# Eight more expert projections ahead of and between the spreading of the gates, with the residual stream kept in DRAM meanwhile

**Profiler page.** The page is one execution under the profiler, slowest core; times in us unless marked ns, Lnnn a source line. Parts: engine busy times, 40 slices in busy tenths (PEclk is TensorE's granted clock), DMA queues, the critical chain, the costliest instruction groups (busy, mean ns, idle before and its releaser), DMA issues.

```text
span 4694.4 us, 51635 instructions
## 1 busy us (share of the span) xinstructions
PE 4352.6 (93%) x20942; PEld 3394.9 (72%) x20942; DVE 2494.8 (53%) x4276; ACT 1489.2 (32%) x2521; POOL 1861.9 (40%) x1021
## 2 busy tenths in 40 slices
PE   7878999997779999999999989988999989989998
PEld 3667755476667888888888876666888867656886
DVE  3675755459868666665444342654433450264434
ACT  3212311034863222222222232653222231353222
POOL 2244423135955444444444433003322336335443
PEclk9998999998889999999999989998999999998999
DMA  5200300331355545545443320001212212102331
GB/s 212 85 31 2 118 32 27 125 102 53 135 193 188 171 161 170 166 162 173 168 159 114 127 77 21 19 1 54 68 59 63 68 36 67 37 1 72 99 91 53
DMA packets 170761, 441.32 MB, mean 94 GB/s; under 512 B 12219, under 2 KB 78971, under 8 KB 167580
## 3 DMA queue, kind: packets, MB, share of 16 engines
q1 hardware_dynamic: 168060, 422.61, 26.7%
q0 software_dynamic: 2464, 15.41, 0.8%
HBM read 402.32 MB, written 35.65 MB: 93 GB/s over the span
## 4 chain that ended last, share of the span: by engine, by line
PE 70%; DVE 5%; POOL 4%; ACT 2%; issue 2%; DMA 0%; POOLq 0%; ACTq 0%; DVEq 0%
PE psum L256 20%; PE psum L255 19%; PE psum L254 19%; PE psum L260 11%; POOL o L1688 2%; PE psum L355 1%; DVE o L1582 1%; POOL Pe L2560 1%; POOL Pd L2562 1%; DVE o L1584 0%; DVE ci L1533 0%; DVE ci L1525 0%; POOL o L1693 0%; DVE oh L1547 0%; DVE best L1529 0%
## 5 line engine op out<-in xcount | busy, mean ns | idle before, releaser
L244 POOL TENSOR_TENSOR pair<-raw_ring,pair 128x1024 fp32r<-128x1024 f32 x502 | 1246.0, 2496 | 2047.4 <-ACT pair L236 1995.1
L236 ACT CAST pair<-raw_ring 128x1024 fp32r<-128x1024 f32 x502 | 509.7, 1045 | 357.4 <-PE psum L256 315.4
L1759 DVE SCALAR_TENSOR_TENSOR h<-psum,mods,h 128x512 f32<-128x512 f32 x512 | 370.5, 747 | 170.5 <-PE psum L256 167.5
L254 PE MATMUL psum<-pfh,pair 128*128 128x512 f32 x1152 | 450.8, 391 | 9.7 <-POOL pair L244 5.4
L256 PE MATMUL psum<-pfh,pair 128*128 128x512 f32 x1152 | 455.3, 395 | 0.0
L255 PE MATMUL psum<-pfl,pair 128*128 128x512 f32 x1152 | 452.9, 393 | 0.0
L254 PE MATMUL psum<-Ah,pair 128*128 128x512 f32 x1024 | 400.0, 391 | 9.8 <-DVE h L1759 4.8
L256 PE MATMUL psum<-Ah,pair 128*128 128x512 f32 x1024 | 405.2, 396 | 0.0
L255 PE MATMUL psum<-Al,pair 128*128 128x512 f32 x1024 | 403.5, 394 | 0.0
L254 PE MATMUL psum<-ffh,pair 128*128 128x512 f32 (+1 forms) x1056 | 377.8, 358 | 26.8 <-ACT rstd L1941 19.3
L255 PE MATMUL psum<-ffl,pair 128*128 128x512 f32 (+1 forms) x1056 | 377.1, 357 | 0.0
(11 more groups left out here) (616 smaller groups left out, 8962.3 us busy)
## 6 DMA issues: line engine op xcount, KB each, us to landing
raw_ring<-wmod SPq DMA_DIRECT2D x144, 512.0 KB, 4.7
raw_ring<-peeru SPq DMA_DIRECT2D x128, 512.0 KB, 4.3
raw_ring<-peerv SPq DMA_DIRECT2D x128, 512.0 KB, 3.7
gates<-stage SPq DMA_DIRECT2D x16, 2048.0 KB, 6.3
Gb<-gates SPq DMA_DIRECT2D x32, 1024.0 KB, 9.2
raw_ring<-win SPq DMA_DIRECT2D x48, 512.0 KB, 4.3
raw_ring<-wgate SPq DMA_DIRECT2D x44, 512.0 KB, 3.5
raw_ring<-wup SPq DMA_DIRECT2D x44, 512.0 KB, 3.6
```

What stands on the lines that cost most here:

```text
L236: ac.e.copy(self.pair(t)[0], k.R.of(t)).then_inc(*k.A.up("hi", t))
L244: po.e.tensor_tensor(lo, k.R.of(t), hi.bitcast(F), ALU.subtract).then_inc(*k.G.up("lo", t))
L254: e.matmul(out, w[0], x[0], start=first, stop=False, skip_group_check=True)
L1759: e.scalar_tensor_tensor(out=h[:, j, :], in0=B.of(("down", gi, j)), scalar=m[:, 40 + j, 0:1], in1=h[:, j, :], op0=ALU.mult, op1=ALU.add).t ...
```

**Old kernel.**

| | us |
|---|---|
| median of 3 runs (4692.39 to 4697.64) | 4694.58 |
| the profiled execution | 4696.16 |
| its span | 4694.4 |
| TensorE busy (93% of the span) | 4352.6 |
| VectorE busy (53%) | 2494.8 |
| GpSimd busy (40%) | 1861.9 |
| ScalarE busy (32%) | 1489.2 |

**Computes.**

```python
def peer(h, wq, subkeys, u_tab, v_tab):
    ...
        q = (hb @ wq).reshape(PEER_BLOCK, PEER_HEADS, 2, PEER_DKEY // 2)
        s = jnp.einsum('thsd,snd->thsn', q, subkeys).astype(jnp.float32)
        s1, i1 = lax.top_k(s[:, :, 0], PEER_TOPK)
        s2, i2 = lax.top_k(s[:, :, 1], PEER_TOPK)
        cand = (s1[..., :, None] + s2[..., None, :]).reshape(PEER_BLOCK, PEER_HEADS, PEER_TOPK * PEER_TOPK)
        sc, ci = lax.top_k(cand, PEER_TOPK)
        e1 = jnp.take_along_axis(i1, ci // PEER_TOPK, axis=-1)
        e2 = jnp.take_along_axis(i2, ci % PEER_TOPK, axis=-1)
        idx = e1 * PEER_KEYS + e2
        gate = jax.nn.softmax(sc, axis=-1).astype(hb.dtype)
        u_sel = u_tab[idx]
        v_sel = v_tab[idx]
        act = jax.nn.gelu(jnp.einsum('td,thkd->thk', hb, u_sel), approximate=False) * gate
        return jnp.einsum('thk,thkd->td', act, v_sel)
```

**Patch.**

- Eight U tiles in place of six are projected before the spreading (`FIRST`), and six more between its units (`BESIDE`: after units 2, 18, 34, 50, 66 and 82), so that 14 are done when the expert stage begins; three follow there (`AHEAD`).
- The outputs of the added tiles need room: the residual stream is written to DRAM after the norm (`hkeep`) and read back, into the place of two of the eight weight slots (`hlate`), when the gates are in DRAM. The expert groups use the six others.
- The modulation weights start 16 tiles later (`MODS`).
- `o1` of every sixteenth unit and of more than half of the last 32 is made by VectorE in four fused operations; GpSimd and ScalarE make the others.
- In the second block's layer norms the banks of the inverse roots (`"rb"`) are 6 and 7, those of the means, and the first projections after them take banks 0 to 5.
- Some buffers and waits of the next stage follow from the new place of the stream.

```diff
-NO, EARLY = 4, 6
+NO, FIRST, EARLY, AHEAD = 4, 8, 14, 17
+BESIDE = {2 + 16 * (n - FIRST): n for n in range(FIRST, EARLY)}
...
-    k.gl0 = [m.take("gl0", 512) for _ in range(EARLY)]
+    k.gl0 = [m.take("gl0", 512) for _ in range(6)]
     k.stage = [m.take("stage", 4096) for _ in range(2)]
+    m.at = k.base + 8192
+    k.gl0 += [m.take("gl0", 512) for _ in range(8)]
+    m.at = 53184 - 6 * 1024 - 2048 * 7
+    k.hlate = v3(m.take("hlate", 4096), 512)
...
-    for n in range(EARLY):
+    for n in range(FIRST):
         project(k, pe, ("U", n), k.px, SEG1)
...
         if u % 32 == 24 and tt < 3:
             choose(tt + 1)
+        if u in BESIDE:
+            project_in(k, pe, ("U", BESIDE[u]), k.px, SEG1, None, SIX)
...
     if u >= 96:
-        return "gates" if u % 3 == 2 else "pool"
+        return ("fused", "vector", "vector", "scalar", "fused", "vector", "vector")[u % 7]
     i = u % 32 - u % 32 // 16
-    return "pool" if u % 16 == 15 else "scalar" if 13 * i % 30 < 13 else "fused"
+    return "vector" if u % 16 == 15 else "scalar" if 13 * i % 30 < 13 else "fused"
...
-        if own_o1(u) in ("pool", "gates"):
-            e.tensor_tensor(v3(k.o1[n], 128), *marks(k, u, 0), ALU.is_equal).then_inc(*V.up("keys", u))
+        if own_o1(u) == "vector":
+            for i in range(4):
+                q = 4 * u + i
+                e.tensor_scalar(k.o1[n][:, 128 * i:128 * i + 128], S["iota"], k.EG[0][:, q:q + 1], k.EG[2][:, q:q + 1], ALU.is_equal,
+                                ALU.mult).then_inc(*V.up("o1", u, i))
...
     for u in range(128):
+        if u in BESIDE:
+            W.hi(ac, ("U", BESIDE[u]))
         gates(u)
         if u > 1:
             spread(u - 2)
+        if u - 3 in BESIDE:
+            gelu(BESIDE[u - 3])
...
+    e.dma_start(k.d["hkeep"], k.h).then_inc(*k.hkeep.up())
...
     for u in range(128):
         n = u % NO
+        if u in BESIDE:
+            W.lo(po, ("U", BESIDE[u]))
...
-        if own_o1(u) == "pool":
-            po.wait_ge(V.at("keys", u))
-            x = v3(k.o1[n], 128)
-            e.tensor_tensor(x, x, bc(k.EG[2][:, 4 * u:4 * u + 4], 2, [128, 4, 128]), ALU.mult).then_inc(*G.up("o1", u))
...
-NG, AHEAD = 64, 9
+NG, MODS = 64, 16
...
     def down(gi):
+        dv.wait_ge(k.hkeep.at(2))
...
-            if t < 98:
-                mods(t)
+            if 0 <= t - MODS < 98:
+                mods(t - MODS)
...
+    po.wait_ge(k.stl[0].at(8), k.stl[1].at(8))
+    e.dma_start(k.hlate, k.d["hkeep"]).then_inc(*k.hkeep.up())
...
-    tensor_along(k, pe, key, segs, SIX)
+    tensor_along(k, pe, key, segs, (6, 7))
...
-                project_abreast(k, pe, [("gate", i, j), ("up", i, j)], fx, segs, lambda q: second_made(k, key, q))
+                project_abreast(k, pe, [("gate", i, j), ("up", i, j)], fx, segs, lambda q: second_made(k, key, q), SIX)
...
-    project_abreast(k, pe, [("dqk", j) for j in range(2)], fx, SEG1, lambda q: second_made(k, "od", q))
+    project_abreast(k, pe, [("dqk", j) for j in range(2)], fx, SEG1, lambda q: second_made(k, "od", q), SIX)
...
-        t += [(("U", n), d["peeru"][n], 1024, min(5, 131 - n), 8, 0) for n in ups(gi)]
-        slots = 7 if gi < 3 else 8 if gi < 63 else 3
+        t += [(("U", n), d["peeru"][n], 1024, min(5, 131 - n), (0, 1, 2, 3, 4, 7), 0) for n in ups(gi)]
+        slots = (0, 1, 2, 3, 4) if gi < 3 else (0, 1, 2, 3, 4, 7) if gi < 63 else 3
...
-    R.load(sp, ("U", AHEAD - 1))
+    R.load(sp, ("U", FIRST + 7))
     for ch in range(16):
         sp.wait_ge(A.at("sp", 8 * ch + 7))
         e.dma_start(gd[ch], k.stage[ch % 2]).then_inc(*k.stl[ch % 2].up())
+        if ch == 0:
+            R.load(sp, ("U", AHEAD - 1))
```

More of the change, by code:

```diff
@@ L213, in __init__ @@
             while due < len(tiles) and due <= i + lead:
-                s = min(range(n), key=lambda s: age[s])
+                s = min(range(n) if isinstance(n, int) else n, key=lambda s: age[s])
                 if age[s] >= i - back:
@@ L1437, in tensor_route @@
             o = slice(128 * i2, 128 * i2 + 128)
-            pe.wait_ge(G.at("o1", u) if own_o1(u) == "pool" else (G if own_o1(u) == "fused" else A).at("o1", u, i2))
+            pe.wait_ge({"fused": G, "vector": V, "scalar": A}[own_o1(u)].at("o1", u, i2))
             i = mm(e, bank[:, o], k.o2[n][:, o], k.o1[n][:, o])
@@ L1448, in own_o1, with marks @@
     if u >= 96:
-        return "gates" if u % 3 == 2 else "pool"
+        return ("fused", "vector", "vector", "scalar", "fused", "vector", "vector")[u % 7]
     i = u % 32 - u % 32 // 16
-    return "pool" if u % 16 == 15 else "scalar" if 13 * i % 30 < 13 else "fused"
-def marks(k, u, which):
-    at = 128 * which + 4 * u % 128
+    return "vector" if u % 16 == 15 else "scalar" if 13 * i % 30 < 13 else "fused"
+def marks(k, u):
+    at = 128 + 4 * u % 128
     return k.sq["iota"].unsqueeze(1).to_broadcast([128, 4, 128]), bc(k.B.of(("eg", u // 32))[:, at:at + 4], 2, [128, 4, 128])
@@ L1581, in vector_route @@
         dv.wait_ge(P.at("sp", u - NO) if u >= NO else None)
-        e.tensor_tensor(v3(k.o2[n], 128), *marks(k, u, 1), ALU.is_equal).then_inc(*V.up("o2", u))
-        if own_o1(u) in ("pool", "gates"):
-            e.tensor_tensor(v3(k.o1[n], 128), *marks(k, u, 0), ALU.is_equal).then_inc(*V.up("keys", u))
+        e.tensor_tensor(v3(k.o2[n], 128), *marks(k, u), ALU.is_equal).then_inc(*V.up("o2", u))
+        if own_o1(u) == "vector":
[3 more added lines that the diff above has]
+                                ALU.mult).then_inc(*V.up("o1", u, i))
         if u % 32 == 31:
@@ L1621, in scalar_route, with gelu @@
     A.name("end", "top")
-    for n in range(EARLY):
-        W.hi(ac, ("U", n))
-        ac.wait_ge(P.at(("U", n), 0))
+    def gelu(n):
+        ac.wait_ge(P.at(("U", n), 0), k.hkeep.at() if n > 5 else None)
         e.activation(k.gl0[n], B.of((("U", n), 0)), AF.Gelu).then_inc(*A.up("gelu", n))
         B.over((("U", n), 0), A.now())
+    for n in range(FIRST):
+        W.hi(ac, ("U", n))
+        gelu(n)
     everyone(k, ac, "top")
@@ L1643, in gates @@
                 e.activation(o[i], o[i], AF.Relu, scale=k.EG[3][:, q + i:q + i + 1], bias=k.EG[2][:, q + i:q + i + 1]).then_inc(*A.up("o1", u, i))
[L1644 to L1647, removed]
     def spread(u):
@@ L1744, in vector_experts @@
     dv.wait_ge(k.stl[0].at(8), k.stl[1].at(8))
-    h, m = k.h, k.mod1
+    h, m = k.hlate, k.mod1
     def up(n):
@@ L1801, in scalar_experts @@
     everyone(k, ac, "route")
-    for i in range(2):
-        ac.wait_ge(k.crow[1 + i].at())
-        e.activation(k.cb2[i], k.cb2[i], AF.Silu).then_inc(*A.up("crow2", i))
     def up(n):
@@ L1827, in scalar_experts @@
                 rounded(n)
+        for i in range(2 if gi == 4 else 0):
+            ac.wait_ge(k.crow[1 + i].at())
+            e.activation(k.cb2[i], k.cb2[i], AF.Silu).then_inc(*A.up("crow2", i))
+        ac.wait_ge(V.at("act", 5) if gi == 3 else None)
         for n in (2 * gi, 2 * gi + 1):
@@ L1833, in scalar_experts @@
         ac.wait_ge(V.at("h2", 63, j), k.G.at("sq3", max(j - 4, 1)) if j > 3 else None)
-        e.square(k.fsq[j % 4], k.h[:, j, :]).then_inc(*A.up("sq3", j))
+        e.square(k.fsq[j % 4], k.hlate[:, j, :]).then_inc(*A.up("sq3", j))
     scalar_column(k, ac, "n3", 4)
@@ L2602, in lay_even @@
     f.P = [m.take("P", 768) for _ in range(3)]
-    f.aff = [Vm1[:, 768 * i:768 * i + 768] for i in range(4)]
+    f.aff = [f.qs[:, i, :] for i in range(4)]
     f.PT = [m.take("PT", 768) for _ in range(2)] + [f.rope[:, 1024:1792]]
@@ L2643, in lay_even @@
     f.four = f.P[1:3] + f.PT[0:2]
-    f.behind = [min(7, max(j, (at_in + 768 * (j + 1) - k.base - 8193) // 512)) for j in range(8)]
 def tensor_rms(k, pe, key, n, sq, mean):
@@ L2764, in latents @@
     def latents(j):
-        e.scalar_tensor_tensor(out=k.X[:, j, 0:512], in0=k.h[:, j, :], scalar=k.vec["final_norm"][:, j:j + 1], in1=B.of(("n3", "rb", 0)),
+        e.scalar_tensor_tensor(out=k.X[:, j, 0:512], in0=k.hlate[:, j, :], scalar=k.vec["final_norm"][:, j:j + 1], in1=B.of(("n3", "rb", 0)),
                                op0=ALU.mult, op1=ALU.mult).then_inc(*V.up("X0", j))
@@ L2821, in scalar_even @@
     for j in range(8):
-        ac.wait_ge(V.at("X0", f.behind[j]))
+        ac.wait_ge(V.at("X0", j))
         for s, (a, b) in enumerate(SEG2):
@@ L2875, in pool_even @@
         e.tensor_tensor(f.fl[j], f.aff[j % 4], f.fh[j].bitcast(F), ALU.subtract).then_inc(*G.up("ev", "f", j))
+    po.wait_ge(k.V.at("X0", 7))
     e.dma_start(f.rope, k.d["rope"]).then_inc(*k.ropel.up())
@@ L3339, in load_order @@
             use(("U", n))
-        for t in (2 * gi, 2 * gi + 1):
+        for t in (2 * gi - MODS, 2 * gi + 1 - MODS):
             i, j = (0, t) if t < 49 else (1, t - 49)
-            if t < 98 and j < 48:
+            if 0 <= t < 98 and j < 48:
                 raw(("wmod2", i, j), d["wmod2"][48 * i + j])
@@ L3424, in sync_program @@
         if t > 0:
-            due = W.when[("U", t + 1)] if t + 1 >= AHEAD else ()
```

(9 more changed lines are left out.)

**Effect.** Run time stayed within half a per cent, down by 0.46%.

The changed kernel takes 4673.55 us (median of 5 runs, 4668.10 to 4676.74) against 4694.58 us: ratio 0.9954, 95% interval 0.9942 to 0.9967, so 21 us faster. The profiled execution has a span of 4668.7 us, 25.7 us under that of before.

A forecast was written before the change was run, and what follows sets the result against it. The prediction took TensorE to bound the expert stage, but not the stretch between routing and experts. Its terms, -75 + 3 + 20 - 13 = -65 us, gave 4,630 us, between 4,604 and 4,662.

The forecast's parts named there:

- A projection's length, 9.4 us: Expert stage: each tile's projection is 24 matmuls of about 391 ns; taking eight out saves 75 us.
- Two tiles ahead of the spreading, about 3 us late: Before the spreading: two projections, 18.8 us of work, go into 16.9 us of TensorE idle time.
- Six tiles between units, 20 us: First 96 units: six projections, 56 us, go into 54.6 us of TensorE idle time; spreading grows by 20 us.
- The splits as roughly paid by the six units moved to VectorE: Spreading: GpSimd's six added splits of 2.5 us roughly equal what the six units moved to VectorE take off it.
- The last 32 units level within 3 us: End of the spreading, 38 us before: the new division of work comes out level within 3 us.
- The reload of the residual stream from DRAM at no cost: After the spreading: the reload meets a busy DMA but replaces transfers of modulation weights, so it costs nothing.
- Banks of their own for the inverse roots, 13 us: Later norm: a 19.3 us wait for the copy becomes a first-operand start, 6.6 us elsewhere; 13 us saved.
- Six weight slots in place of eight: Expert groups: strongest way to a slower time, starving the stage by 1 us per 64 groups; slower given 0.03.
- The slower time that was priced for it, about 4,746 us: Whole kernel: 1 us for each of 64 expert groups, with a spreading that grows by 75 us.

**Why the prediction was wrong.**

The direction was right, the time was not: 4,630 us (4,604 to 4,662) was forecast, 4673.55 measured. In the profiled executions the kernel became 25.7 us shorter in place of 65. Of the 39.3 us between them, 26.9 are in the expert groups, which fell by 48.1 us and not by 75, and 13.6 in the spreading, which grew by 33.6 us (34.4 and -0.8) and not by 20.

- **A projection's length, 9.4 us: wrong, and the largest miss.** It was 24 times the mean length of a matmul, 391 ns. Matmuls overlap; in the expert groups, once TensorE is busy without a gap, one starts each 0.228 us. So a projection is 5.5 us by the window, and moving six tiles back into the groups lengthened them by 32.1 us, 5.35 each. Eight tiles are worth about 43 us there, not 75. A window of the kernel before had the figure: 439 matmuls in 100 us. The groups fell by 5 us more than that, which was not isolated.
- **Two tiles ahead of the spreading, about 3 us late: the number held, by luck.** The forecast put 18.8 us of work into 16.9 us of TensorE's idle time. At 5.5 us each the two fitted: TensorE's wait for VectorE's choice of experts fell from 14.7 to 6.9 us and did not vanish. The stretch grew by 3.3 us because two VectorE instructions of that choice, which ran beside GpSimd's splits of the two added tiles, took 4.51 and 1.18 us where they had taken 2.29 and 0.22.
- **Six tiles between units, 20 us: wrong.** Taken by themselves they lengthened the first 96 units by 43.7 us (191.2 to 234.9), 7.3 each. TensorE's idle time was taken for room. But it was idle because GpSimd, busy 98%, sets the pace there. The four buffers were to carry GpSimd on for about 8 us of a hold; they carried it on for 4.3 to 5.7, as it was at work on the first or second unit ahead when the hold began, and then it stood still for 3.4 to 4.4 us in each hold of 7.1 to 7.5 us, at a granted clock near 0.75. With each projection cut to 3 of its 24 matmuls the stretch takes 203.9 us; with GpSimd's split cut as well 193.8. So the hold costs 31.0 us and the split 10.1. With two projections between units and six buffers of each kind in place of four, GpSimd waits 3.4 us for TensorE and the stretch is 4.8 us longer than with none, the two splits alone.
- **The splits as roughly paid by the six units moved to VectorE: the sizes held, the use did not.** A split took 2.4 us (2.5 was said), 14.4 for six, and the scaling that GpSimd gave away had taken 14.6. But without projections that move shortened the stretch by only 9.3 us (200.5 to 191.2): GpSimd's busy time stayed (186.5 and 186.9 us), since its other tiles took 935 ns each in place of 889, and only 13.9 us of its waits for VectorE went. And this gain would have been there without the projections.
- **The last 32 units level within 3 us: held,** 37.1 to 36.3. **The reload of the residual stream from DRAM at no cost: held as far as it shows;** the wait ahead of the first gates is 16.0 us against three of 14.9 us in sum, and is 15.9 with no projection between units.
- **Banks of their own for the inverse roots, 13 us: right mechanism, near in size.** The wait for the copy of the inverse roots, 19.3 us, became a wait of 9.1 us for the first operand: 10.2 us. The 6.6 us that the forecast took for such a start are those of another norm.
- **Six weight slots in place of eight: no loss,** as forecast. TensorE runs 438 matmuls in 100 us in the groups, against 439. The slower time that was priced for it, about 4,746 us, leaves out the 3 us of the two early tiles; its own terms give 4,749.

**The main cause of the measured outcome.** Tiles were moved out of the expert groups at 5.35 us each, and six of the eight went to a place where they cost 7.3 each. So the expert layer, meant to give 52 of the 65 us, gives 11.2 us net in the traces: the groups 48.1 less and the last 32 units 0.8 less, the first 96 units 34.4 more and the stretch ahead of them 3.3 more. The new banks give 10.2 us. These two make up 21.4 of the 25.7 us. With none of the six tiles between units the kernel takes 4656.80 us, 0.9936 of before, and the traces put 11.6 us of its lead over the changed kernel on the six (43.7 lost, 32.1 gained). With the banks alone put back the kernel takes 4692.27 us, ratio 1.0009 to before (0.9992 to 1.0026), and nothing is left; but that does not make the banks the whole gain, as 8.6 us of it are a wait of 15.2 us in a second norm, where the kernel before waits 6.6 us. Not isolated: 4.4 us less after the feed-forward's start, 1.8 of the 12.0 us ahead of it, and 1.9 us more ahead of the expert layer; the matmul rate after the feed-forward's start varies from run to run by as much.

**What to carry to other kernels.**

Cost moved TensorE work by how far apart matmuls start in a window in which TensorE is never idle, not by their lengths (0.228 us against 0.39 here). Idle time of TensorE beside a stage that another engine paces is room only if buffers let that engine run on through the whole hold, and only if the moved work brings nothing to that engine. Look at the pacing engine's own books, its busy time and its waits, before and after: here GpSimd's gave all of the 43.7 us. TensorE's units in blocks of 16 misled, as TensorE catches up later on what a hold delays. Putting one part of a change back measures that part only if nothing else moves with it: here a second norm began to wait. And a term that comes out as forecast may do so by luck: look whether the engine that was to be late is the one that was.

**What the runs showed of the hardware.**

The matmul rate is not fixed by the granted clock. The stretch from 1600 to 1700 us, in the expert groups, of the run in which each projection between units computed one of its eight slices and GpSimd's six splits there covered 8 of 1024 columns:

```profile
1600.00:1700.00 100.00, 100.00 (x431) 80.98 (x430) 81.73 (x91) 27.39 (x35) 51.20 (x18) 1.00 0.52 172
```

431 matmuls at a granted clock of 1.00, where the other runs have 438 or 439; its groups took 1374.9 us against 1349.3 to 1349.7 in the four runs with the same work there. Between 3400 and 3500 us the runs have 570 to 580 matmuls, also at 1.00. So one profiled execution alone can mislead by over 20 us in a whole time, and the stretches that a change touches say more than spans. What makes the rate differ is open.

The gelus between units made ScalarE change its tables: seven loads of 1283 ns in the first 96 units, where there were none. The Trainium skill ("ScalarE: Activation LUTs", What ACT_TABLE_LOAD costs) gives about 1283 ns for one, and the trace agrees. They cost little here: with the splits cut to 8 columns, the loads still there and one slice of each projection left, the 96 units took 193.8 us against 191.2 with no projection between them.

A split on GpSimd can lengthen a VectorE instruction beside it: a 128x2048 product took 4.51 us in place of 2.29 and a 128x128 bitwise AND 1.18 in place of 0.22. A reduction that ran beside the second of these splits kept its 2.29 us, and what makes the difference was not looked into.
